# A hybrid decoder step: weight panels loaded from another queue, evacuation order, score pairs and chunk slots

## The chip, the cores and the metric

The kernel runs on one core of one Trainium2 chip. The metric is the device time of one execution in microseconds (us); times before and after are medians of runs on the same chip. Engines are named as in the profile: PE is TensorE, DVE is VectorE, ACT is ScalarE, POOL is GpSimd, SP is SyncE. A name with a q (SPq, ACTq) is that engine's sequencer, where DMAs are issued.

## What is computed

The reference is one layer of a decoder for a prompt of 512 rows and a sample of 8 x 4 rows, model width 1024, in fp32. Cut to what matters here:

```python
h = _rmsnorm(x, g_mix)
z = h @ w_in                       # u | v_A | q | k | v | gate_A | gate_B
u = gelu(u); va = _rmsnorm(gelu(va), g_v)
a = u * (tril(w_s) @ va + b_s)     # branch A, in chunks of 128 rows
q = _rotary(_rmsnorm(q, g_q), pos); k = _rotary(_rmsnorm(k, g_k), pos)
b, kv_states = mix_b(q, k, v)      # branch B: three groups of 8 heads, window and dilation
                                   # (128, 1), (512, 4), (2048, 16), combined by softmax weights
x = x + (sigmoid(gate_a) * (a @ w_oa) + sigmoid(gate_b) * (b @ w_ob)) @ w_o
x = x + square(relu(_rmsnorm(x, g_ffn) @ w_ff1)) @ w_ff2
x = x + sigmoid(_rmsnorm(x, g_ple) @ w_ple_gate) * (pe @ w_ple_proj)
```

The prompt attends to itself. The sample rows attend to key and value caches of 128, 512 and 1024 positions, and the shifted caches are outputs too.

## The kernel before

**Panels and units.** The weights come in panels of 1024 rows by 256 columns (1 MB; `oa` and `ob` are 512 by 512, `pj` 256 by 1024), listed in `PANELS`: for each of three groups q, k, v of two panels each, then `va`, `u`, `ga`, `oa`, `gb`, `ob`, `wo`, `pj`; the feed-forward panels and the last gate follow in loops that the change does not touch. A panel is computed in units, listed in `UNITS`, and slot s is the turn of unit s on every engine. The natural kinds (q, k, v, va) have three units, two of 256 prompt rows and a short one for the sample; their unit u writes bank u % 3 of `gm`. The other kinds have units of 128 output columns (two to a panel, four for `oa` and `ob`) and use two banks of `gm` in turn.

**Splitting.** Each fp32 product is three matmuls of high and low parts. A panel lands in `w_raw` in two halves; ScalarE casts each half to `w_hi` (`split_hi`, L610), VectorE subtracts to get `w_lo` (`split_lo`, L1331), and TensorE starts a panel when both are done. `w_hi` and `w_lo` have two buffers, `w_raw` has one, so the load of a panel waits for `w_lo_done` of the panel before it. In slot (p, 0), the first of panel p, panel p + 1 is split.

**Order on the engines.** Every engine runs its own loop over the slots, in order. ScalarE's slot: the samples' squares, `split_hi` in slot (p, 0), `evacuate` (it waits for the unit's end and copies `gm` out), the copies of transposes that TensorE made in this slot's turn (`take_transposes`), the exponentials of the score pieces, and the copy of an output (`take_output`). VectorE's slot: for the kinds that aren't natural `split_lo` first; then the special steps of single slots, the work on the unit (rotation of heads, gelu), the maxima of scores (`take_scores`), for natural kinds `split_lo`, and the chunks. TensorE runs a unit and between its matmuls the small steps that the plan lists for the slot before (transposes, scores, values). SyncE's loop issues the panel loads (L494, at each slot (p, 0) the load of p + 1), the chunk loads of the first two groups (L506), the queries (L515), and the values' way back (L553).

**Score pieces.** The prompt's attention is cut into 32 pieces, `PIECES`; 16 are of the first group, 8 of each other. Pieces for which `paired` holds are done two at a time, one in the bank `psS` and one in bank 3 of `gm`; the others one at a time in `psS`. ScalarE writes the next piece's mask into a bank behind the exponential there (L907).

**Chunks.** The sample's attention runs on VectorE over 86 chunks of the caches, in a ring of 5 buffers (`kv`): a chunk of keys is multiplied by the queries and reduced, a chunk of values is multiplied by the weights and added. The string `CHUNKS_IN_SLOT` says how many chunks VectorE takes in each slot. A chunk load waits until the chunk five before it is used; GpSimd issues those of the third group (L1836). When the last chunks are done a few small steps follow: `den_all` on VectorE, the product `ds` on TensorE, `acc_ready` on VectorE, the product `sb` on TensorE, whose copies `ob` needs.

Of the kernel before, what the change touches and what calls it, by code (L numbers as in the profile page):

```python
# [38 lines left out]
PANELS = []  # L39
# [7 lines left out]
P_FF = len(PANELS)  # L47
NATURAL = ("k", "q", "v", "va")
COLS = {"oa": 512, "ob": 512, "pj": 1024}
# [28 lines left out]
def panel_end(p):  # L78

    if p < P_FF:  # L80
        return max(u for u in range(U_FF) if UNITS[u][0] == p) + 1
    return U_FF + 2 * (p - P_FF + 1)
# [14 lines left out]
PIECES = [(0, 2 * c + x, b) for c in range(H // 2) for b in range(2) for x in range(2)] + [(1, h, 0) for h in range(H)] + [(2, h, 0) for h in range(H)]  # L97
# [3 lines left out]

def paired(j):

    return PIECES[j][0] < 2


def score_bank(j):
# [10 lines left out]
for _g in range(NG):  # L118
    for _kind in ("keys", "values"):
        CHUNKS += [(_kind, _g, _j, 2) for _j in range(0, KEYS[_g], 2)] + [(_kind, _g, KEYS[_g], 1)]  # L120
NCH = len(CHUNKS)
RING = 5
CHUNKS_IN_SLOT = ("000000000002112112101102101102213212102102012101112212"
                  "002113222110020112010100121222200000000000")
CHUNKS_AT = {_s: int(_n) for _s, _n in enumerate(CHUNKS_IN_SLOT)}
CH_SLOT = [_s for _s in sorted(CHUNKS_AT) for _ in range(CHUNKS_AT[_s])]
assert len(CH_SLOT) == NCH, (len(CH_SLOT), NCH)
# [26 lines left out]
def _plan_tjobs():  # L154
    n = 0
    order = []
    for s in range(SLOTS):
        if s >= 2 and UNITS[s - 2][1] in ("k", "q") and UNITS[s - 2][4] < 2:
            order.append((s, ("qk", s - 2)))
        if s - 1 in S_AT:  # L160
            order.append((s, ("pt", S_AT[s - 1])))
        if s == 53:
            order.append((s, ("ws",)))
        if s == 65:
            order += [(s, ("mix", g)) for g in range(4)] + [(s, ("mixs",))]
        if s == KEYS_END[2] + 1:
            order.append((s, ("m1",)))
        if s == KEYS_END[2] + 3:
            order.append((s, ("m2",)))
        if s == KEYS_END[2] + 5:  # L170
            order.append((s, ("ds",)))
        if s == VALUES_END + 1:
            order.append((s, ("sb",)))
        if s == 77:
            order += [(s, ("bt", c)) for c in range(4)]
        if 88 <= s < 96:
            order.append((s, ("x", s - 88)))
        if s == 95:
            order.append((s, ("xs",)))
        if 96 <= s < 98:  # L180
            order.append((s, ("p", s - 96)))
        if s == 98:
            order.append((s, ("ps",)))
    order += [(SLOTS, ("y", m)) for m in range(KD)]
    for s, job in order:
        TJOBS.setdefault(s, []).append(job)
        TINDEX[job] = n
        n += 1
# [38 lines left out]
def build(nc, t):  # L227

    ctx = ExitStack()
    with ctx:  # L230
# [255 lines left out]
        def _(sp):  # L486
            def load_panel(p, j=None, pp=None):

                pp = p if pp is None else pp
                for hh in range(2):  # L490
                    if not (isinstance(pp, int) and pp == 0):
                        sp.wait_ge(w_lo_done, 2 * (pp - 1) + hh + 1)
                    nk = 1024 // (256 if j is not None or p >= P_PG else COLS.get(PANELS[p][0], 256))
                    sp.dma_start(w_raw[:, hh].rearrange("p (k n) -> p k n", k=nk), wview(p, hh, j)).then_inc(w_landed[hh], 16)  # L494
# [31 lines left out]
                sp.dma_start(dst[:], t[name].partition_broadcast(128)).then_inc(const_in, 16)  # L526
            for s in range(SLOTS):
                p, kind, g, i, sub = UNITS[s]
                if sub == 0 and p + 1 < len(PANELS):
                    load_panel(p + 1)  # L530
                if s == 0:
                    for i, name in ((1, "g_ffn"), (2, "g_ple")):
                        sp.dma_start(gcol[:, i], t[name].rearrange("(k p) -> p k", p=128),
                                     allow_slow_non_contiguous=True).then_inc(const_in, 16)

                if s == 4:
                    sp.wait_ge(h_lo_done, KD + 1)
                    for n in range(RING):
                        load_chunk(n)
                if s == 10:  # L540
                    load_queries(0)
                for g in range(1, NG):
                    if s == max(KEYS_END[g - 1] + 3, UNIT["q", (g, 1, 2)] + 6):
                        load_queries(g)
                for n in range(RING, NCH):
                    if s == CH_SLOT[n - RING] + 3 and CHUNKS[n][1] < 2:
                        load_chunk(n)
                if s in V_BACK:
                    g = V_BACK[s]
                    sp.wait_ge(v_stored[g], V_STORES[g])  # L550
                    src = t[f"kvp{g}"][1].rearrange("(n a) (h d) -> n a h d", a=4, d=HD)
                    for a in range(4):
                        sp.dma_start(V[g % 2][:, a, :, 0:HD], src[:, a]).then_inc(v_residues, 16)  # L553
                if s == 50:
                    sp.wait_ge(pv_ready, 24)
                    sp.wait_ge(o_moved, 256)
                    sp.wait_ge(v_stored[1], V_STORES[1])
                    sp.dma_start(gv_b[:], t["g_v"].partition_broadcast(128)).then_inc(const2_in, 16)
                    sp.dma_start(bs_b[:], t["b_s"].partition_broadcast(128)).then_inc(const2_in, 16)
                    sp.dma_start(fold[:], t["c_fold"]).then_inc(const2_in, 16)  # L560
                    sp.dma_start(ws_nat[:], t["w_s"].rearrange("g t s -> t g s")).then_inc(const2_in, 16)
                    sp.dma_start(same_b, t["c_same"]).then_inc(const2_in, 16)
                if s == 57:
                    sp.wait_ge(t_out, TINDEX[("ws",)] + 1)
                    for b in range(NB):
                        sp.dma_start(wsT4[T * b:T * b + T], wsT[0:T, :, 0:T]).then_inc(ws_rows, 16)
                if s == 86:
                    sp.wait_ge(values_used, kind_count(NCH - 1))
                    sp.dma_start(xn[:], t["x_prompt"].rearrange("(b p) d -> p b d", p=128)).then_inc(x2_in, 16)
                    sp.dma_start(xs[:], t["x_sample"]).then_inc(x2_in, 16)  # L570
                    sp.wait_ge(t_ready, TINDEX[("sb",)] + 1)
                    sp.dma_start(pn[:], t["p_prompt"].rearrange("(b p) d -> p b d", p=128)).then_inc(p_in, 16)
                    sp.dma_start(pns[:], t["p_sample"]).then_inc(p_in, 16)
# [22 lines left out]
        def _(act):  # L596
# [7 lines left out]
            def split_hi(pp, r, free):  # L604

                for hh in range(2):
                    act.wait_ge(w_landed[hh], (pp + 1) * 16)
                    if hh == 0 and free is not None:
                        act.wait_ge(unit_ready, free)
                    nc.scalar.copy(w_hi[:, r, hh * 1024:(hh + 1) * 1024], w_raw[:, hh]).then_inc(w_hi_done, 1)  # L610

            def stage_slot(u):

# [247 lines left out]
            for s in range(SLOTS):  # L861
# [2 lines left out]
                    square_samples(s - 1)  # L864
                if s >= 2 and UNITS[s - 2][1] in ("k", "q") and UNITS[s - 2][4] == 2:
                    store_sample_heads(s - 2)
                if sub == 0:
                    split_hi(p + 1, (p + 1) % 2, panel_end(p - 1) if p >= 1 else None)
                if s - 1 in MERGED:
                    merged_hi(MERGED[s - 1])  # L870
                if s >= 1 and UNITS[s - 1][1] in ("va", "u"):
# [1 line left out]
                if s >= 1 and UNITS[s - 1][4] == 2 and UNITS[s - 1][1] == "v":  # L873
                    act.wait_ge(unit_out, s)
                evacuate(s)
                if kind == "pj":
                    if sub == 0:
                        act.wait_ge(unit_ready, UNIT["wo", 7] + 1)
                    gained_hi(0, sub, zc(UNIT["wo", sub]))
# [11 lines left out]
                for job in SJOBS.get(s, []):  # L891
                    j = job[1]
# [425 lines left out]
        def _(dve):  # L1318
# [259 lines left out]
            for s in range(SLOTS):  # L1578
# [80 lines left out]
                if s == KEYS_END[2] + 5:  # L1659
                    dve.wait_ge(top_exp, 1)  # L1660
                    vec.tensor_tensor(sm[:, 2], sm[:, 2], sm[:, 5], ALU.mult).then_inc(den_all, 1)
                if s == VALUES_END + 1:
                    dve.wait_ge(t_out, TINDEX[("ds",)] + 1)
                    link(vec.reciprocal(sm[:, 6], sm[:, 6]))
                    link(vec.tensor_tensor(sm[:, 5], sm[:, 5], sm[:, 6], ALU.mult))
                    dve.wait_ge(values_used, kind_count(NCH - 1))
                    link(vec.tensor_tensor(acc[:, 0], acc[:, 0], acc[:, 1], ALU.add))
                    vec.tensor_tensor(acc[:, 0].rearrange("p (h d) -> p h d", d=HD), acc[:, 0].rearrange("p (h d) -> p h d", d=HD),
                                      bc(sm[:, 5], 2, HD), ALU.mult).then_inc(acc_ready, 1)
                if s == VALUES_END + 2:  # L1670
                    dve.wait_ge(t_out, TINDEX[("sb",)] + 1)
                    vec.tensor_tensor(x2_lo[:, 4:8, SEQ:NT], sq[:, 0, 0:4 * NS].rearrange("p (c n) -> p c n", c=4),
                                      x2_hi[:, 4:8, SEQ:NT].bitcast(F32), ALU.subtract).then_inc(ab_lo, 1)
# [344 lines left out]
```

## Time and profile before

| | us |
|---|---|
| median of 3 runs | 1116.49 |
| lowest and highest | 1113.86, 1116.92 |
| the profiled execution | 1118.78 |
| its span, first to last instruction | 1117.2 |
| PE busy, share of the span | 1061.9, 95% |
| DVE busy | 709.4, 64% |
| ACT busy | 430.3, 39% |
| POOL busy | 251.3, 22% |
| mean granted TensorE clock | 0.98 |

The profile is of one execution, so single rows are read against its own span. The slots run up to about 665 us; the feed-forward loops and the last gate fill the rest. The share of busy time is a mean over stages with different limits, so a stage is read by its own stretch. A wait that the profile puts down to an engine is put down to what came last; "idle" behind a row is the time that its engine stood still just before it, and the arrow names what ended that.

### The profile page before, as it was taken

Reading aid. Unit: us, or ns where it says so; the run is one execution under the profiler, and the core shown is the slowest. Engines: PE = TensorE matmul, PEld = TensorE weight load, DVE = VectorE, ACT = ScalarE, POOL = GpSimd, SP = SyncE. Lnnn points to the kernel's source line nnn. Section 1 sums busy time; section 2 is a strip of 40 time slices with the busy share of each in tenths; the row PEclk is TensorE's granted clock in tenths of the full one; section 3 lists DMA queues with packets and bytes.
Section 4 is the critical chain, followed back from the end, with each engine's and each line's share of the span. In section 5 each row is a group of like instructions: output and inputs, shape, how many; then the busy total and the mean of one; then the engine's idle time right before and its main releaser. Section 6 shows DMA issues by size and latency. Waiting matters only on the chain.

```text
span 1117.2 us, 21085 instructions
## 1 busy us (share of the span) xinstructions
PE 1061.9 (95%) x8508; PEld 1045.8 (94%) x8508; DVE 709.4 (64%) x917; ACT 430.3 (39%) x737; POOL 251.3 (22%) x390
## 2 busy tenths in 40 slices
PE   8989889998997899899899999999999999999997
PEld 8989889998997799899899989999999999999996
DVE  5679687997987688798945354444444444435552
ACT  5341555536523554324245453322321331233331
POOL 2441233124420005575600210010010011012300
PEclk9999999999998899899899999999999999999998
DMA  6646445677677646475762235555656546645512
GB/s 192 209 131 234 170 138 188 219 229 208 201 240 220 196 152 212 140 210 150 219 211 95 76 114 174 183 178 191 193 164 194 194 159 203 200 160 171 175 51 81
DMA packets 130703, 196.18 MB, mean 176 GB/s; under 512 B 32080, under 2 KB 108144, under 8 KB 128832
## 3 DMA queue, kind: packets, MB, share of 16 engines
q1 hardware_dynamic: 105680, 122.46, 34.8%
q0 software_dynamic: 10816, 64.36, 18.0%
q10 hardware_dynamic: 14128, 8.26, 2.5%
q8 instruction: 55, 0.90, 0.3%
q14 instruction: 24, 0.20, 0.1%
HBM read 186.07 MB, written 62.00 MB: 222 GB/s over the span
## 4 chain that ended last, share of the span: by engine, by line
PE 60%; DVE 14%; DMA 8%; issue 5%; SPq 5%; POOL 4%; ACT 4%; ACTq 0%; DVEq 0%; POOLq 0%
PE gm L1054 55%; DMA w_raw<-in_w_in 5%; SPq L506 3%; DVE w_lo L1331 3%; POOL kv L1836 2%; DVE kv L1459 2%; DMA out_kvp<-V 1%; POOL st L1878 1%; ACT prob L900 1%; DVE st L1353 1%; DVE kv L1500 1%; DVE fin L1373 1%; ACT w_hi L610 1%; DVE acc L1506 1%; SPq L553 1%
## 5 line engine op out<-in xcount | busy, mean ns | idle before, releaser
L1054 PE MATMUL gm<-h_hi,w_hi 128*128 128x272 f32 x1088 | 229.5, 292 | 3.5 <-issue 1.8
L1054 PE MATMUL gm<-h_hi,w_lo 128*128 128x272 f32 x1088 | 226.5, 290 | 0.0
L1054 PE MATMUL gm<-h_lo,w_hi 128*128 128x272 f32 x1088 | 225.7, 289 | 0.0
L610 ACT CAST w_hi<-w_raw 128x1024 fp32r<-128x1024 f32 x150 | 150.9, 1045 | 186.4 <-PE gm L1054 116.5
L1331 DVE TENSOR_TENSOR w_lo<-w_raw,w_hi 128x1024 fp32r<-128x1024 f32 x150 | 177.9, 1227 | 35.8 <-ACT w_hi L610 33.6
L1030 PE MATMUL gm<-w_hi,h_hi 128*128 128x256 f32 x640 | 187.9, 294 | 6.6 <-issue 5.7
L1031 PE MATMUL gm<-w_hi,h_lo 128*128 128x256 f32 x640 | 181.4, 283 | 0.0
L1032 PE MATMUL gm<-w_lo,h_hi 128*128 128x256 f32 x640 | 180.7, 282 | 0.0
L1054 PEld LDWEIGHTS gm<-h_hi,w_hi 128*128 128x128 f32 x1088 | 172.1, 190 | 4.6 <-issue 3.9
L1054 PEld LDWEIGHTS gm<-h_lo,w_hi 128*128 128x128 f32 x1088 | 172.2, 190 | 0.0
L1054 PEld LDWEIGHTS gm<-h_hi,w_lo 128*128 128x128 f32 x1088 | 171.3, 190 | 0.0
L1054 PE MATMUL gm<-x_hi,w_hi 128*128 128x272 f32 x640 | 134.2, 291 | 4.5 <-DVE x_lo L1626 4.5
L1054 PE MATMUL gm<-x_hi,w_lo 128*128 128x272 f32 x640 | 133.2, 290 | 0.0
L1054 PE MATMUL gm<-x_lo,w_hi 128*128 128x272 f32 x640 | 132.7, 289 | 0.0
L1030 PEld LDWEIGHTS gm<-w_hi,h_hi 128*128 128x128 f32 x640 | 121.3, 189 | 10.2 <-issue 8.7
L1032 PEld LDWEIGHTS gm<-w_lo,h_hi 128*128 128x128 f32 x640 | 121.9, 190 | 0.0
L1031 PEld LDWEIGHTS gm<-w_hi,h_lo 128*128 128x128 f32 x640 | 121.3, 190 | 0.0
L1825 POOL DMA_DIRECT2D out_kvs<-in_cache_kv_w x64 | 34.5, 540 | 382.3 <-PE gm L1054 337.8
L1054 PEld LDWEIGHTS gm<-x_hi,w_hi 128*128 128x128 f32 x640 | 101.4, 190 | 4.7 <-issue 4.7
L1541 DVE TENSOR_TENSOR z<-gm,rb 128x544 f32<-128x544 f32 x40 | 29.0, 724 | 117.9 <-PE gm L1054 117.9
L1054 PEld LDWEIGHTS gm<-x_lo,w_hi 128*128 128x128 f32 x640 | 101.4, 190 | 0.0
L1054 PEld LDWEIGHTS gm<-x_hi,w_lo 128*128 128x128 f32 x640 | 100.6, 190 | 0.0
(264 smaller groups left out, 1488.9 us busy)
## 6 DMA issues: line engine op xcount, KB each, us to landing
w_raw<-in_w_ff SPq DMA_DIRECT2D x64, 512.0 KB, 5.2
out_kvs<-in_cache_kv_w POOLq DMA_DIRECT2D x64, 510.0 KB, 4.2
w_raw<-in_w_in SPq DMA_DIRECT2D x60, 512.0 KB, 6.6
kv<-in_cache_kv_w SPq DMA_DIRECT2D x128, 128.0 KB
kv<-in_cache_kv_w SPq DMA_DIRECT2D x64, 256.0 KB
out_kvs<-in_cache_kv_w POOLq DMA_DIRECT2D x32, 508.0 KB, 4.8
kv<-in_cache_kv_w POOLq DMA_DIRECT2D x128, 64.0 KB, 3.6
w_raw<-in_w_o SPq DMA_DIRECT2D x8, 512.0 KB, 4.3
```

Source lines behind the costliest of these rows:

```text
L506: sp.dma_start(dst, src).then_inc(chunk_landed[n % RING], 16)
L553: sp.dma_start(V[g % 2][:, a, :, 0:HD], src[:, a]).then_inc(v_residues, 16)
L610: nc.scalar.copy(w_hi[:, r, hh * 1024:(hh + 1) * 1024], w_raw[:, hh]).then_inc(w_hi_done, 1)
L1030: nc.tensor.matmul(out, lh, wh, start=k == 0, stop=False)
L1031: nc.tensor.matmul(out, ll, wh, start=False, stop=False)
L1032: last = nc.tensor.matmul(out, lh, wl, start=False, stop=k == KD - 1)
L1054: last = nc.tensor.matmul(gm[:, 2 * b2 + half, 0:HALF], w, x[:, k0 + k, half * HALF:(half + 1) * HALF], start=first, stop=end)
L1331: vec.tensor_tensor(w_lo[:, r, cols], w_raw[:, hh], w_hi[:, r, cols].bitcast(F32), ALU.subtract).then_inc(w_lo_done, 1)
L1459: link(vec.tensor_tensor(c, c, bc(Qb[:], 1, nk), ALU.mult))
L1541: vec.tensor_tensor(z[:, r].rearrange("p (n c) -> p n c", n=2), gm[:, 2 * b2:2 * b2 + 2, 0:HALF], rb[:].rearrange("p (n c) -> p n c", n=2) ...
L1825: pool.dma_start(dst, src).then_inc(cache_copied, 16)
L1836: pool.dma_start(dst, src).then_inc(late_landed[n % RING], 16)
```

## The change

The loads of panels 2 to 38 move from SyncE to ScalarE: a new `load_weights` is called in slot (p, 1) for panel p + 2, behind that slot's `evacuate`; it waits for `w_lo_done` of panel p + 1. SyncE keeps panels 0 and 1 and all panels from the feed-forward on. In natural kinds ScalarE's `evacuate` goes ahead of `split_hi`; in the others the order stays. `paired` now holds for pieces 24 to 29 too. The first five chunk loads go out one at a time in slots 4 to 8, each when the unit before the last is done, instead of all in slot 4. `CHUNKS_IN_SLOT` is changed in 20 places, so that for one the second group's keys end in slot 55 instead of 53 and its values in 68 instead of 67; the last chunk stays in slot 84. `ds`, `sb` and VectorE's two steps around them come one slot later each.

```diff
@@ paired, the chunks' slots, the plan of transposes
-    return PIECES[j][0] < 2
+    return j < 30
...
-CHUNKS_IN_SLOT = ("000000000002112112101102101102213212102102012101112212"
-                  "002113222110020112010100121222200000000000")
+CHUNKS_IN_SLOT = ("000000000101112112101102011102212213002102012101112112"
+                  "111113122110031112020000120313200000000000")
...
-        if s == KEYS_END[2] + 5:
+        if s == VALUES_END + 1:
             order.append((s, ("ds",)))
-        if s == VALUES_END + 1:
+        if s == VALUES_END + 2:
             order.append((s, ("sb",)))
@@ SyncE
-                if sub == 0 and p + 1 < len(PANELS):
-                    load_panel(p + 1)
+                if s == 0:
+                    load_panel(1)
...
                 if s == 4:
                     sp.wait_ge(h_lo_done, KD + 1)
-                    for n in range(RING):
-                        load_chunk(n)
+                if 4 <= s < 4 + RING:
+                    sp.wait_ge(unit_ready, s - 1)
+                    load_chunk(s - 4)
@@ ScalarE
+            def load_weights(p):
+
+                for hh in range(2):
+                    act.wait_ge(w_lo_done, 2 * (p - 1) + hh + 1)
+                    nk = 1024 // COLS.get(PANELS[p][0], 256)
+                    act.dma_start(w_raw[:, hh].rearrange("p (k n) -> p k n", k=nk), wview(p, hh)).then_inc(w_landed[hh], 16)
...
-                if sub == 0:
-                    split_hi(p + 1, (p + 1) % 2, panel_end(p - 1) if p >= 1 else None)
+                if sub == 0 and kind not in NATURAL:
+                    split_hi(p + 1, (p + 1) % 2, panel_end(p - 1))
...
                 evacuate(s)
+                if sub == 0 and kind in NATURAL:
+                    split_hi(p + 1, (p + 1) % 2, panel_end(p - 1) if p >= 1 else None)
+                if sub == 1 and p + 2 < P_FF:
+                    load_weights(p + 2)
@@ VectorE
-                if s == VALUES_END + 1:
+                if s == VALUES_END + 2:
                     dve.wait_ge(t_out, TINDEX[("ds",)] + 1)
...
-                if s == VALUES_END + 2:
+                if s == VALUES_END + 3:
                     dve.wait_ge(t_out, TINDEX[("sb",)] + 1)
```

## Rows read from the trace of the kernel before

**Rows 1.** Busy time by stretches: width, then PE, PEld, DVE, ACT, POOL, clock, DMA.

```profile
28.00:84.00 56.00, 53.08 (x451) 52.86 (x450) 39.27 (x82) 22.79 (x38) 23.61 (x25) 1.00 0.53 169
84.00:140.00 56.00, 52.47 (x436) 50.82 (x435) 45.68 (x58) 21.12 (x39) 10.44 (x15) 0.97 0.59 202
140.00:252.00 112.00, 106.19 (x935) 102.70 (x934) 99.62 (x146) 56.33 (x121) 25.43 (x29) 1.00 0.62 194
252.00:336.00 84.00, 77.94 (x657) 76.31 (x656) 71.63 (x105) 39.70 (x83) 33.14 (x43) 0.98 0.70 216
336.00:420.00 84.00, 71.91 (x535) 69.16 (x536) 63.09 (x76) 41.23 (x92) 2.72 (x5) 0.92 0.62 189
420.00:476.00 56.00, 49.62 (x369) 49.06 (x368) 45.73 (x55) 21.86 (x40) 31.04 (x52) 0.91 0.61 181
476.00:560.00 84.00, 79.87 (x611) 78.90 (x610) 76.33 (x79) 27.87 (x41) 53.30 (x100) 0.96 0.67 192
560.00:665.00 105.00, 103.46 (x833) 102.81 (x831) 48.77 (x61) 52.15 (x82) 13.19 (x13) 1.00 0.37 117
```

**Rows 2.** The same view, one short stretch behind a wait.

```profile
122.60:126.00 3.40, 3.39 (x17) 3.02 (x16) 3.37 (x5) 2.89 (x7) 0.00 (x0) 0.51 0.73 222
```

**Rows 3.** Waits of PE over the span: total us, times, longest.

```profile
PE psT L1146 <- ACT prob L900: 11.3, 5, 3.4
PE psS L1208 <- ACT psS L907: 10.4, 2, 6.6
...
PE gm L1054 <- DVE x_lo L1626: 4.5, 1, 4.5
PE psT L1159 <- DVE sm L1661: 3.4, 1, 3.4
```

**Rows 4.** Waits of ACT, 28 to 560.

```profile
ACT w_hi L610 <- DMA w_raw<-in_w_in: 67.2, 25, 8.9
```

**Rows 5.** SyncE's queue in order of time: start, us, what it issued.

```profile
31.46 14.20 SPq L506 DMA_DIRECT2D kv<-in_cache_kv_w  x20
...
106.45 0.98 SPq L494 DMA_DIRECT2D w_raw<-in_w_in  x2
...
367.34 1.06 SPq L494 DMA_DIRECT2D w_raw<-in_w_in  x2
```

**Rows 6.** ScalarE in order of time, slot 54.

```profile
351.11 1.04 ACT L610 CAST w_hi<-w_raw 128x1024 fp32r<-128x1024 f32 x1 [3.60 <-DMA w_raw<-in_w_in]
...
355.73 0.59 ACT L907 CAST psS<-masks 128x512 f32<-128x512 bf16 x1
```

**Rows 7.** TensorE in order of time: a pair of pieces (first, last of 16), a single.

```profile
260.33 0.37 PE L1208 MATMUL psS<-kT,qT 64*128 64x128 f32 x1
...
261.22 0.27 PE L1208 MATMUL gm<-kT,qT 64*128 64x128 f32 x1
...
392.96 1.16 PE L1208 MATMUL psS<-kT,qT 64*128 64x128 f32 x8
```

**Rows 8.** ScalarE in order of time: evacuations in an `oa` and a `ga` panel.

```profile
477.12 0.61 ACT L689 COPY z<-gm 128x544 f32<-128x544 f32 x1 [2.39 <-PE gm L1054]
...
501.17 0.63 ACT L682 ACTIVATE tha<-gm 128x544 f32<-128x544 f32 x1 [5.39 <-PE gm L1054]
```

**Rows 9.** Panel loads of L494, 476 to 560: issue to landing.

```profile
DMA to landing us min/median/max: 3.8/6.0/7.5
```

**Rows 10.** The costliest groups of the page: busy, mean ns, idle before.

```profile
L610 ACT CAST w_hi<-w_raw 128x1024 fp32r<-128x1024 f32 x150 | 150.9, 1045 | 186.4 <-PE gm L1054 116.5
L1331 DVE TENSOR_TENSOR w_lo<-w_raw,w_hi 128x1024 fp32r<-128x1024 f32 x150 | 177.9, 1227 | 35.8 <-ACT w_hi L610 33.6
```

**Rows 11.** VectorE in order of time, `acc_ready`'s chain.

```profile
556.67 0.20 DVE L1664 RECIPROCAL sm<-sm 128x8 f32<-128x8 f32 x1
...
557.82 0.69 DVE L1668 TENSOR_TENSOR acc<-acc,sm 128x512 f32<-128x512 f32 x1
```

**Rows 12.** Panel loads of L494, 84 to 336: issue times in ns, then landing.

```profile
L494 SPq DMA_DIRECT2D w_raw<-in_w_in x28: 368/440/2950, 90.2 to 335.9; - x28
...
DMA to landing us min/median/max: 4.1/7.9/15.2
```

## Prediction

> **What bounds the kernel now.** I read the busy time by stretches first [rows 1]. TensorE is busy nearly everywhere, so what can be had is where it idles or runs at the lower of its two clock levels. Idle time of a stretch is its width less PE's busy time; what the clock costs is about the width times (1 - PEclk). From 28 to 560 us the idle times are 2.9, 3.5, 5.8, 6.1, 12.1, 6.4 and 4.1, together 40.9 us, and the clock's shares 0, 1.7, 0, 1.7, 6.7, 5.0 and 3.4, together 18.5 us. That is a pool of 59.4 us. Behind it, from 560 to 665, 1.5 us are idle, and the later work is not touched. The clock's share hangs on the idle time: after a wait for exponentials the granted clock was 0.51, the level of 1.2 GHz, for 3.4 us with 17 matmuls, 5 per us [rows 2], where 140 to 252 at the full level has 935 in 112 us, 8.3 per us [rows 1].
>
> Then I read who ended TensorE's waits [rows 3]: ScalarE's exponentials (11.3 us), ScalarE's next mask in the score bank (10.4), the low part of branch A's result (4.5), and VectorE's small sums for the samples (3.4). ScalarE in turn is held by one thing above all: it waits 67.2 us, 25 times, for weight panels [rows 4], and while it does it evacuates nothing, since `split_hi` stands ahead of `evacuate`. The panels are late because SyncE's queue is in order and their loads stand behind others': 20 chunk DMAs ran from 31.46 to 45.66 before a panel could go, and the panel loads of 106.45 and 367.34 came after other chunks' waits too [rows 5].
>
> VectorE is second. In 84 to 336 it is busy 45.68 + 99.62 + 71.63 = 216.9 of 252 us, 86%; the densest stretch of the table is 476 to 560, 76.33 of 84, 91% [rows 1]. I use 91% as a ceiling below.
>
> **The change part by part.** The profiled execution took 1118.8 (span 1117.2), 2.3 over the median of 1116.5. The sum is made against its span and then taken off the median.
>
> *First chunks one by one.* The 14.2 us block of 20 chunk DMAs [rows 5] goes out in five pieces, each behind a unit, and panels don't queue behind them. The only idle time in 28 to 84 is 2.9 us [rows 1], TensorE's wait for the panel that did. Gain 2.9. The five new waits on SyncE hold up only the queries, which are due later than slot 8; if they are late, VectorE's first chunks slip, and the cover is its idle time in 28 to 84 (39.27 busy of 56) [rows 1].
>
> *84 to 336: panels from ScalarE's queue, evacuation first.* A panel's load is now issued in the second unit of the panel two before it, behind that unit's evacuation and a wait for `w_lo_done`. In the natural panels SyncE would issue it at about that time if it were free, so SyncE's lateness is what goes. Evacuating first takes two casts of 1.04 us [rows 6] out of the way from a unit's end to VectorE's work on it. The pool here is 3.5 + 5.8 + 6.1 idle and 3.4 of clock, 18.8. VectorE is late next: 216.9 us of work at 91% need 238.4, so 13.6 at most. I take 12, between 4 (a third of the pool: only lateness as plain as that of rows 5) and 13.6, nearer the upper end because rows 4 has a late panel in 25 cases. SyncE loses waits. ScalarE gains one, for `w_lo`; behind it stand copies of transposes and exponentials of the same slot, and the exponentials need maxima that stand behind the same `w_lo` on VectorE anyhow. The Trainium skill (DMA: Bandwidth & Descriptors, Queues, rings and completion order) says that each DMA engine takes turns between the queues, a packet at a time. By that rule a panel on its own queue passes chunks issued before it, and this term would be at its upper end; no row here has a panel on another queue than SyncE's, so the sum does not use it.
>
> *336 to 420: scores in pairs.* Today each of eight pieces waits for a mask that ScalarE writes after the exponential of the piece before; the mask of 355.73 was that late because ScalarE sat until 351.11 for a panel [rows 6]. With six pieces in three pairs on two banks, three score passes go. A single of 8 matmuls took 1.16 us, a pair of 16 from 260.33 to 261.49 also 1.16, since its halves run beside each other [rows 7]: 3 x 1.1 = 3.3 of TensorE's own work. The pool is 12.1 + 6.7 + 3.3 = 22.1; VectorE's 63.1 us at 91% need 69.3 of 84, so 14.7 at most. I take 13.5, between 6 and 14.7. What it adds is a mask in the `gm` bank, which natural units leave free.
>
> *420 to 476.* The load issued in slot 63 leaves later than today, while ScalarE is full of `va`'s squares, and the wait for branch A's low part (4.5) stays. No row shows the delay; I bound it by nothing and by two landings of 7.5 in place of 6.0 [rows 9] with a cast and a subtraction (2.3) [rows 10], 5.3. I take 2, as the medians of two landings add nothing. Loss 2.
>
> *Panels in blocks of two units (u, ga, gb, wo).* Here `split_hi` stays ahead of the evacuation, and the load is issued only once the last unit of the panel before is evacuated. Two units last 12.0 (5.39 + 0.63 each) [rows 8]. In them must fit: evacuation 0.63, issue 0.37, landing L, a cast 1.05 and a subtraction 1.23 [rows 10], which is 3.3 + L. With L = 6.0, the median of 476 to 560, that is 9.3, hidden with 2.7 to spare; with 7.5, the longest there [rows 9], it is too. Cost 0; if that cover is gone, L - 8.7 in each of 13 panels.
>
> *oa01 and ob00.* Units of 3.0 (2.39 + 0.61) [rows 8], and ScalarE waits for the next panel's landing before it evacuates the first. TensorE needs that bank after two units, 6.0. ScalarE is ready after 0.63 + 0.37 + 6.0 + 1.05 + 0.61 = 8.7. A new stall of 2.7 each, between 0.5 (L = 3.8) and 4.2 (L = 7.5): loss 5.4.
>
> *`ds` and `sb` a slot later.* TensorE's 3.4 us for VectorE's small sums [rows 3] go, and the clock's 3.4 of 476 to 560 [rows 1]: gain 6.8. But `acc_ready` now stands behind `split_lo` of a two-unit panel on VectorE: 9.3 after the panel's start, plus its own chain from 556.67 to 558.51 [rows 11], 11.1. TensorE comes to `sb` in the middle of the second unit, at 9.0. A new wait of 2.1, between 0 and 3.6.
>
> *ScalarE's issues.* 37 panels, two DMAs each of 0.37 to 0.44 [rows 12], some 30 us on an engine that is busy 56.33 of 112 us at its densest [rows 1]. Mostly its idle time hides them; in about 12 natural panels ScalarE may be the late one, 0.8 each, so between 0 and 9.6. I take 2, nearer to nothing, as idle is half of its time.
>
> Sum: 2.9 + 12 + 13.5 - 2 + 6.8 - 5.4 - 2.1 - 2 = 23.7. The profiled execution would take 1118.8 - 23.7 = 1095.1, the median 1116.5 - 23.7 = 1092.8. I predict 1093; the terms' bounds, added in squares, give 1087 to 1107 for this case.
>
> **The rivals.** *Landings come no sooner.* The DMA engines are 59 to 70% busy in 84 to 336 [rows 1], and one landing took 15.2 us [rows 12]. If that is their load and not the place in SyncE's queue, panels leave earlier and land when they did: 12 falls to 4 and 13.5 to 6, and the time is 1116.5 - 8.2 = 1108. Against it: 476 to 560 has a median landing of 6.0 [rows 9] at a DMA share of 0.67 [rows 1], and 84 to 336, with the key chunks on the same queue, 7.9 [rows 12]. The Trainium skill (DMA: Bandwidth & Descriptors, Issuing engines are not separate DMA queues) speaks for this rival: whoever issues them, DMAs share the same 16 engines, and spreading saves only issue time. By that rule 1108 is the result; the trace agrees with it only as far as the late issues of rows 5 are issue time.
>
> *VectorE is the bound already.* If it can't go over its 86% of 84 to 336, the 12 is nothing, and in 336 to 420 its 63.1 need 73.3, so 10.7 instead of 13.5: 23.7 - 14.8 = 8.9, and the time is 1108 too. Against it: it waits in order for ScalarE's evacuations, and those come sooner.
>
> *Slower: ScalarE held by landings.* In two-unit panels the load leaves about a unit later than from SyncE, and ScalarE and VectorE stand in order behind it. From L = 8.7 each of 13 panels stalls TensorE, and `oa01`, `ob00` and `sb` grow with L at once. The gains are gone where 13 (L - 8.7) + 3 (L - 6.0) = 23.7, at L = 9.7. At L = 10.5 the loss is 36.9 and the time 1116.5 + 13.2 = 1130. For it: landings up to 15.2 [rows 12]. Against it: none over 7.5 in 476 to 560 [rows 9].
>
> *All of the pool.* If VectorE reaches 93% in 84 to 336 and none of the new stalls appears: 18.8 + 16 + 2.9 + 6.8 = 44.5, which gives 1072.
>
> **How the numbers follow.** Forecast 0.51; landings no sooner 0.14; VectorE the bound 0.16; slower 0.14; all of the pool 0.05. About 0.3%, 3.4 us, is what a measurement of this kernel can tell from no change. The forecast, the best case and 0.26 of the two middling rivals lie below 1113: faster 0.82. The other 0.04 of those and 0.02 of the slower case lie within 0.3%: same 0.06. Slower is 0.12. The range goes from 1078, between the forecast's low end and the best case, to 1114, which takes in both middling rivals; it leaves out the slower case and a little below, under 2 in 10.
>
> **What would show it.** Right: no wait of TensorE near 60 us; ScalarE's 67 us for panels mostly gone before slot 60; no wait on the mask in the score bank; no wait on the small sums. New, as costed: waits of 2 to 3 us at the third units of `oa01` and `ob00` and of about 2 at `sb`. Wrong: panels landing over 8.7 after 400 us, with TensorE waiting for `w_lo` at the start of two-unit panels; or landings of 84 to 336 still near 8 with ScalarE waiting for them; or VectorE at 91% there with TensorE waiting on it at less gain than 13.

## The result and the profile after

The changed kernel takes 1110.5 us (median of 20 runs, 1105.0 to 1115.9) against 1116.9 for the kernel before (median of 20 runs beside it): a ratio of 0.9944, 95% interval 0.9926 to 0.9962. That is 6.4 us faster, where 23.7 were forecast. The profiled execution took 1115.9 with a span of 1114.3, so it is one of the longer ones, 5.4 over its median, and by the two profiles alone the gain is 2.9; rows are read against that span.

The same stretches as in [rows 1], after the change (width, PE, PEld, DVE, ACT, POOL, clock, DMA share, GB/s):

```profile
28.00:84.00 56.00, 56.00 (x478) 56.00 (x477) 41.17 (x82) 23.27 (x39) 23.39 (x28) 1.00 0.55 180
84.00:140.00 56.00, 45.81 (x375) 44.82 (x374) 42.70 (x54) 18.38 (x35) 8.59 (x12) 0.88 0.56 189
140.00:252.00 112.00, 107.91 (x945) 105.16 (x944) 97.53 (x144) 58.86 (x124) 25.43 (x30) 0.98 0.62 197
252.00:336.00 84.00, 79.10 (x680) 77.50 (x678) 70.56 (x103) 39.41 (x84) 32.83 (x43) 1.00 0.66 212
336.00:420.00 84.00, 73.76 (x581) 72.21 (x582) 69.68 (x81) 44.97 (x101) 2.51 (x5) 0.90 0.63 197
420.00:476.00 56.00, 49.42 (x367) 48.86 (x366) 46.68 (x55) 21.16 (x34) 27.91 (x49) 0.91 0.54 165
476.00:560.00 84.00, 77.77 (x601) 76.53 (x600) 72.33 (x73) 26.88 (x40) 55.48 (x104) 0.98 0.66 193
```

28 to 84 has no idle time left. But 84 to 140 has 10.2 us of it where before had 3.5, and its clock fell from 0.97 to 0.88. 336 to 420 still idles 10.2 at a clock of 0.90. The five largest waits of TensorE (28 to 600; total us, times, longest), to set beside [rows 3]:

```profile
PE psT L1158 <- ACT prob L912: 13.3, 3, 10.1
PE gm L1066 <- DVE z L1416: 6.5, 1, 6.5
PE gm L1042 <- issue: 6.5, 2, 5.6
PE gm L1066 <- ACT z L697: 4.7, 2, 3.3
PE gm L1066 <- DVE x_lo L1638: 4.6, 1, 4.6
```

The wait on the mask in the score bank is gone and so is the one on the small sums. In their place there is a wait of 10.1 us on an exponential, one of 6.5 on the samples' join `z` on VectorE, and one of 5.6 at a panel's start (339.7 us). Here is the first, on ScalarE in order of time:

```profile
99.90 0.39 ACTq L673 DMA_DIRECT2D out_kvp<-V  x1
100.33 1.49 ACTq L618 DMA_DIRECT2D w_raw<-in_w_in  x2
...
107.35 0.58 ACT L650 COPY z<-gm 128x512 f32<-128x512 f32 x1
117.94 1.04 ACT L611 CAST w_hi<-w_raw 128x1024 fp32r<-128x1024 f32 x1 [10.01 <-DMA w_raw<-in_w_in]
123.11 1.04 ACT L611 CAST w_hi<-w_raw 128x1024 fp32r<-128x1024 f32 x1 [4.12 <-DMA w_raw<-in_w_in]
124.06 0.83 ACT L912 ACTIVATE prob<-psS,O_blk 128x256 f32<-128x256 f32 x2
```

The panel's load left at 100.33, 6 us sooner than the one of [rows 5], yet ScalarE has its first half at 117.9 and its second at 123.1. The exponentials of the slot stand behind the split, so TensorE got its `prob` only at 125.0. SyncE meanwhile, with no panels to wait for, issues chunk loads alone. The view merges 40 of them; the last 32 go out from 89.3 to 112.7 us with no pause over 0.6:

```profile
74.41 38.31 SPq L506 DMA_DIRECT2D kv<-in_cache_kv_w  x40
```

And this is what the DMA queues moved from 110 to 122 us (queue: packets, MB, share of the 16 engines; q1 is SyncE's, q10 ScalarE's):

```profile
q1 hardware_dynamic: 477, 1.55, 32.0%
q0 software_dynamic: 32, 0.52, 12.0%
q10 hardware_dynamic: 489, 0.48, 11.4%
```

Nearly the same number of packets, but the panel's are 1 KB (a row of 256 columns) and the chunks' 3.2 KB on average, so the panel got a quarter of the two queues' bytes. That is the late rest of the panel. Each half reports its landing by 16 semaphore events, and in the trace 8 of them come by 105.8 us (second half 107.7) and the other 8 from 113.7 to 117.9 (120.3 to 123.1). The landings of panels became, for 84 to 336 (to set beside [rows 12]) and for 336 to 420:

```profile
L618 ACTq DMA_DIRECT2D w_raw<-in_w_in x26: 374/540/2442, 87.1 to 322.0; - x26
DMA to landing us min/median/max: 3.7/7.0/21.9
...
L618 ACTq DMA_DIRECT2D w_raw<-in_w_in x8: 374/449/711, 339.8 to 403.5; - x8
DMA to landing us min/median/max: 6.3/8.1/13.2
```

From 84 to 336 the median fell a little, from 7.9 to 7.0, and the longest grew from 15.2 to 21.9. From 336 to 420 before had a median of 5.1 and 15.2 at the longest, so there the median grew. The time is lost above all where a long landing met a slot with exponentials or a panel's start right behind it: 7.6 us at unit 20 and 7.4 at unit 54.

### The profile page after: what moved, and what is told of

It reads as the page before. It is cut to its first block, busy times and chain, and to the rows that moved or that the text cites. A ratio compares the mean times of both kernels' runs of the same rounds, so it can differ in the third digit from the quotient of the medians.

```text
span 1114.3 us, 21086 instructions
## 1 busy us (share of the span) xinstructions
PE 1056.8 (95%) x8507; PEld 1043.2 (94%) x8508; DVE 710.2 (64%) x917; ACT 430.8 (39%) x737; POOL 249.0 (22%) x390
## 3 DMA queue, kind: packets, MB, share of 16 engines
q0 software_dynamic: 10816, 64.36, 17.7%
## 4 chain that ended last, share of the span: by engine, by line
PE 70%; DVE 11%; DMA 7%; issue 4%; ACT 4%; POOL 2%; ACTq 1%; SPq 0%; DVEq 0%; POOLq 0%
PE gm L1066 52%; DMA w_raw<-in_w_in 6%; PE gm L1042 4%; PE gm L1043 4%; PE gm L1044 4%; DVE kv L1471 2%; DVE kv L1512 1%; DVE w_lo L1343 1%; POOL st L1890 1%; ACT prob L912 1%; DVE acc L1518 1%; PE psS L1220 1%; PE gm L1050 1%; PE gm L1051 1%; PE psT L1150 1%
## 5 line engine op out<-in xcount | busy, mean ns | idle before, releaser
L1066 PE MATMUL gm<-x_hi,w_hi 128*128 128x272 f32 x640 | 134.8, 292 | 10.1 <-ACT z L697 4.7
L1553 DVE TENSOR_TENSOR z<-gm,rb 128x544 f32<-128x544 f32 x40 | 29.0, 724 | 117.9 <-PE gm L1066 117.9
```

Of the source, the lines that this page charges most:

```text
L1066: last = nc.tensor.matmul(gm[:, 2 * b2 + half, 0:HALF], w, x[:, k0 + k, half * HALF:(half + 1) * HALF], start=first, stop=end)
L1553: vec.tensor_tensor(z[:, r].rearrange("p (n c) -> p n c", n=2), gm[:, 2 * b2:2 * b2 + 2, 0:HALF], rb[:].rearrange("p (n c) -> p n c", n=2) ...
```

## The experiments

To place the time, the end of a unit in one trace is subtracted from its end in the trace of before, both counted from the end of unit 0. Each row is one execution. What a kernel is ahead of before, in us, at the end of some units (negative: behind):

| kernel | 9 | 20 | 53 | 63 | 75 | 79 | 85 | 91 |
|---|---|---|---|---|---|---|---|---|
| the changed kernel | 3.2 | -3.8 | 1.0 | 5.7 | 5.6 | -0.2 | 6.5 | 2.8 |
| e1, loads back on SyncE | 3.2 | 7.6 | 15.7 | 20.1 | 21.6 | 17.6 | 24.1 | 21.9 |
| e2, before + queue | -6.2 | -6.3 | -13.3 | -12.6 | -12.9 | -15.5 | -17.3 | -17.8 |
| e5, before + evacuation | 3.2 | 7.6 | 14.5 | 15.7 | 17.5 | 17.5 | 17.9 | 17.9 |
| e7, before + slots | 3.2 | 6.2 | 6.2 | 6.4 | 9.1 | 3.0 | 6.2 | 6.2 |
| e10, e1 with a quarter of the chunks' bytes | 3.2 | 7.6 | 17.1 | 30.7 | 33.7 | 27.1 | 34.1 | 31.9 |
| e11, e1 without pairs | 3.2 | 7.6 | 16.0 | 20.0 | 22.5 | 16.3 | 22.8 | 20.9 |
| e12, e5 with `ds` later | 3.2 | 7.6 | 14.4 | 16.8 | 16.4 | 16.4 | 22.9 | 20.3 |

Unit 9 is the first behind the first chunk loads, 20 is the short unit of the seventh panel (`q102`: kind q, group 1, first panel, third unit), 53 the last of the values, 63 the last of `u`, 75 the last before `oa01`, 79 its last, 85 the unit of `ds`, 91 the last of `ob00`.

**e1: the changed kernel with the loads back on SyncE.**

```diff
-                if s == 0:
-                    load_panel(1)
+                if sub == 0 and p + 1 < len(PANELS):
+                    load_panel(p + 1)
...
-                if sub == 1 and p + 2 < P_FF:
-                    load_weights(p + 2)
```

> The changed kernel with only the panel loads put back on SyncE's queue (issued in slot (p, 0) for p + 1, as before); evacuation order, pairs, chunk slots and the later ds stay. Theory S (a panel on ScalarE's queue shares the 16 DMA engines, packet by packet, with a backlog of chunk loads on SyncE's queue and so lands late): the three landings of 14 to 22 us in the changed kernel (panels used in units 20, 54 and 60) go, with them about 7.6 + 7.4 + 6.2 = 21 us of lateness at those units, of which some comes back as late issues as before; 1095 to 1104 us. Theory D (the move of the loads was worth something and the other parts, pairs, evacuation and slots, gained less than costed): it is slower than the changed kernel, 1112 to 1118 us. In both, the waits of 5.7 us in oa01 and 2.7 us at ob00 are gone.

Measured: 1094.0 us, ratio to before 0.9805 (0.9774 to 0.9836). It undoes the part that the change is named after, and is 16.5 us faster than the changed kernel by the medians (15.5 by the two ratios). Its first stretches have nothing left to idle for:

```profile
84.00:140.00 56.00, 55.93 (x487) 54.77 (x487) 52.82 (x70) 23.90 (x46) 13.23 (x16) 1.00 0.68 228
140.00:252.00 112.00, 109.85 (x974) 106.88 (x974) 100.17 (x145) 63.41 (x136) 28.96 (x37) 1.00 0.65 204
```

Both theories had the waits in `oa01` and at `ob00` gone, and that was wrong: the kernel loses 4.0 us between units 75 and 79 here too. So the queue is not all of that loss. The table places the rest: with the chunks' old slots (e5, e12) nothing is lost there, with the new slots alone (e7) 6.1.

**e2: the kernel before with the move of the loads alone** (`load_weights` added and called as in the change, SyncE's `load_panel(1)` only at slot 0).

> The kernel before with only the panel loads moved to ScalarE's queue; the five first chunks still go out together in slot 4, the evacuation still stands behind the split. Theory S: landings of 14 to 22 us in 84 to 420 as in the changed kernel, and a longer time than before: 1120 to 1135 us. Theory D: landings of 84 to 336 have a median under 7.9 us, none over 15, and the time is 1105 to 1112 us, about the whole of what the change brought.

Measured: 1142.1 us, ratio 1.0251 (1.0216 to 1.0287), slower even than theory S had it. The panels' load of slot 4 met the block of 20 chunk DMAs and cost 9.3 us by unit 8; TensorE waited for `w_lo` three times:

```profile
PE gm L1039 <- DVE w_lo L1340: 16.8, 3, 7.5
```

Theory D, that the queue brought what gain there was, falls. But late landings are not the whole loss: from 84 to 336 they are about as in before (median 5.9, longest 15.7). At unit 36 alone 10.7 us go, because ScalarE stood at a panel's issue itself for 9.0 us from 234.0 on, though `w_lo_done` had come at 230.7. Stores of V were still on its queue, 256 bytes a packet, in equal number with the chunks' (from 238 to 242 us 227 packets to 228). TensorE then waited 8.4 us for ScalarE's `O_blk`. No panel's issue takes over 2.5 us in the changed kernel.

**e3: chunk loads held until the panel has landed.**

```diff
                     if s == CH_SLOT[n - RING] + 3 and CHUNKS[n][1] < 2:
+                        fp, _, _, _, fs_ = UNITS[CH_SLOT[n - RING] + 1]
+                        sp.wait_ge(w_landed[1], 16 * min(fp + (3 if fs_ else 2), P_FF))
                         load_chunk(n)
```

> The changed kernel with one more wait in SyncE's queue: a chunk load goes out only once the panel that ScalarE has last asked for has landed, so that chunks and panels share the DMA engines less. Theory S: no panel of 84 to 420 lands later than 10 us after its issue, the waits of TensorE at about 125, 340 and 384 us go or halve, and the time falls by 8 to 18 us to 1093 to 1103, unless chunks then come late to VectorE (its waits on kv would show it, and the time would be 1105 to 1115). Theory C (the panels are late because of what stands ahead of them on ScalarE's own queue, stores of V and late issues): landings and time stay within 3 us of the changed kernel's 1110.

Measured: 1116.1 us, ratio 1.0006 (0.9989 to 1.0023). The panel that unit 20 waited behind still landed 12.5 and 14.1 us after its issue, since the chunks issued before it were still under way, and the chunks that waited were now late themselves (VectorE's waits):

```profile
DVE kv L1514 <- DMA kv<-in_cache_kv_w: 13.4, 6, 6.0
...
DVE kv L1473 <- DMA kv<-in_cache_kv_w: 6.4, 5, 2.9
```

The time lies above every range given. It tells S from C no further: the hold-up only moved, and this wait in SyncE's order gained nothing.

**m1: the landing by itself.** One execution of loads alone, with nothing computed: nine chunks as in the kernel on SyncE's queue, a panel loaded beside them (two of the stretches):

```diff
+            for n in range(9):
+                for tt in range(T):
+                    sp.dma_start(*chunk0(n, tt))
...
+            for hh in range(2):
+                act.dma_start(*panel(hh))
```

> Loads only; the whole computation is left out. Six stretches one after another: nine chunks of the first group alone; a panel alone on ScalarE's queue; the panel on ScalarE's queue beside nine chunks on SyncE's; the panel on SyncE's queue behind the first three of nine chunks; the panel on ScalarE's queue beside the same chunks cut into pieces of about 1 KB; beside second-group chunks (2 KB rows); beside loads of the same size and row length from 128 consecutive rows. Theory S (the DMA engines take one packet of each queue in turn, so a panel of 1 KB packets gets a quarter of the bytes beside 4 KB packets): alone 4 to 6 us; beside 4 KB packets 12 to 20; beside 1 KB pieces about half of that, 6 to 10; beside 2 KB rows in between; behind three chunks on one queue about 8 + 4 = 12, with both halves close together. Rival (the engines share by bytes, the load alone counts): beside 4 KB packets and beside 1 KB pieces the same landing within 2 us.

Measured, each time the two halves of one panel: alone (L533), on ScalarE's queue beside chunks of 4 KB rows (L538), on SyncE's queue behind three of nine chunks (L504), on ScalarE's beside loads of 2 KB rows from 128 consecutive rows (L554):

```profile
L533 ACTq DMA_DIRECT2D w_raw<-in_w_in x2: 409/470/531, 27.9 to 28.4; - x2
DMA to landing us min/median/max: 3.6/4.1/4.6
...
L538 ACTq DMA_DIRECT2D w_raw<-in_w_in x2: 374/458/542, 36.1 to 36.5; - x2
DMA to landing us min/median/max: 5.8/8.5/11.3
...
L504 SPq DMA_DIRECT2D w_raw<-in_w_in x2: 452/474/497, 70.4 to 70.9; - x2
DMA to landing us min/median/max: 5.6/6.2/6.9
...
L554 ACTq DMA_DIRECT2D w_raw<-in_w_in x2: 417/482/547, 219.1 to 219.5; - x2
DMA to landing us min/median/max: 9.1/10.9/12.7
```

On its own queue the second half lands after 11.3 us, on SyncE's after 6.9, alone after 4.6. Beside second-group chunks (L549, rows of 2 KB too) it was 7.7 and 13.5, and there the queues' packets were again equal in number (196 to 203 us):

```profile
q1 hardware_dynamic: 487, 0.94, 36.4%
q10 hardware_dynamic: 484, 0.47, 21.2%
```

Beside the loads from consecutive rows (L554) it was 687 and 686 (225 to 230 us), and beside the 4 KB rows (L538) 189 and 182 (42 to 46), 0.62 against 0.18 MB. The equal turns belong to the later part of a landing: in the four us before, 38 to 42, the panel had 854 packets and the chunks 111.

The 12 us that I expected behind three chunks was wrong: on SyncE those chunks cost time ahead of the panel's issue, 8.0 us for twelve DMAs, and little after it. Counted from the first chunk's issue, the panel was in after 15.4 us on SyncE's queue and after 14.8 on its own, so m1 shows the longer landing and not that the queue of its own costs time; that is e1's part. The stretch with 1 KB pieces (3.8 and 5.5 us) decides nothing, as loads that small left no backlog (a DMA share of 0.18 from 101 to 183 us). That the shares go by packet rests on the counts of packets, in m1 and in the changed kernel.

**e9 and e10: chunk loads at a quarter of their bytes, with either queue.**

```diff
                 for dst, src in chunk_loads(n):
+                    if n >= RING and nk == 2:
+                        dst, src = (dst[:, 0:1, 0:256], src[:, :, 0:1, 0:256]) if g == 0 else (dst[:, 0:128], src[:, :, 0:128])
                     sp.dma_start(dst, src).then_inc(chunk_landed[n % RING], 16)
```

> The changed kernel, with the chunk loads on SyncE's queue (first two groups, from the sixth chunk on) cut to a quarter of their columns; three quarters of these cache rows are left out of the sample's attention. Order, waits and number of DMAs stay. Theory S (the panels on ScalarE's queue are late because they take turns with the chunks' packets): the panels used at units 20 and 54 land in under 9 us instead of 16 to 22, TensorE's waits of 10 us at 125 and of 5.6 us at 340 go, and the time is 1090 to 1100 us. Theory C (they are late because of V's stores ahead of them on their own queue): 1106 to 1112 us.

> The same cut of the chunk loads with the panel loads back on SyncE's queue: the control, with the same part of the cache rows left out. Theory S: the two queues then hardly differ, and this is within 5 us of the run with the loads on ScalarE's queue, while at full chunks they are 16.5 us apart (1110.5 and 1094.0). If the queue itself is worse whatever the chunks are, this is 10 us or more below it. By itself: 1086 to 1094 us, since the loads that SyncE issues behind chunks leave sooner.

Measured: 1090.1 us with the loads on ScalarE's queue and 1086.9 on SyncE's, ratios 0.9772 (0.9739 to 0.9806) and 0.9743 (0.9713 to 0.9773). The order, the waits and V's stores are those of the changed kernel, and 20.4 us are gone; of the 16.5 between the queues 3.2 are left. With SyncE's queue the smaller chunks bring 7.1 by themselves (1094.0 to 1086.9), so some 13 of the 20.4 are what chunks and panels cost each other across the two queues. Landings with ScalarE's queue, 84 to 336:

```profile
L620 ACTq DMA_DIRECT2D w_raw<-in_w_in x30: 374/549/2402, 88.1 to 332.4; - x30
DMA to landing us min/median/max: 3.5/5.5/7.7
```

Theory C falls: V's stores ahead of the panel don't by themselves make it late. The chunks' bytes do. Beside full chunks the stores do take turns: from 104 to 111 us in the changed kernel 250 of ScalarE's packets were V's pieces of 256 bytes. What that costs was not run apart.

**e4 and e11: the pairs, alone and taken away from e1** (`paired(j)` as `j < 30` on the kernel before; as `PIECES[j][0] < 2` on e1).

> The kernel before with only pieces 24 to 29 done in pairs. By the forecast's own sum three score passes of 1.1 us go and the waits of TensorE on the mask in the score bank (10.4 us, 2 times) with them; the late panels stay. If the pairs alone are worth what was forecast for 336 to 420: 1116.9 - 13.5 = 1103 us. If the stretch is set by the panel's landing and the mask wait only moves to it (gm <- w_hi or psT <- prob): 1110 to 1117 us.

> The kernel with the loads back on SyncE, and pieces 24 to 29 again one at a time. Theory V (what the pairs gain up to the samples' join is taken back there, since VectorE is the late one): 1093 to 1097 us. If the pairs are worth what the forecast gave 336 to 420 once no panel is late: 1100 to 1107 us.

Measured: e4 1113.7 us, ratio 0.9987 (0.9969 to 1.0004); e11 1094.5, ratio 0.9803 (0.9772 to 0.9834) beside e1's 0.9805. The pairs are worth nothing that can be measured, on either base. TensorE's waits show where the gain goes: first before (336 to 402 us), then e4 (336 to 402), then e11 and e1 (336 to 385):

```profile
PE psS L1208 <- ACT psS L907: 10.4, 2, 6.6
PE gm L1054 <- DVE z L1404: 1.7, 1, 1.7
```

```profile
PE gm L1054 <- DVE z L1404: 9.2, 1, 9.2
PE psT L1146 <- ACT prob L900: 5.3, 1, 5.3
PE psO L1225 <- ACT O L818: 2.7, 1, 2.7
```

```profile
PE psS L1218 <- ACT psS L917: 5.6, 2, 5.4
PE gm L1064 <- DVE z L1414: 2.9, 1, 2.9
```

```profile
PE gm L1064 <- DVE z L1414: 8.0, 1, 8.0
PE psT L1156 <- ACT prob L910: 5.2, 1, 5.2
```

The wait on the mask becomes one for an exponential, nearly as long (e11 5.4, e1 5.2). TensorE then comes 2.0 us sooner to the first unit of `u` (362.4 against 364.4), and there it waits for VectorE's join of `va012`'s samples, which reads the bank that the unit needs; that join is 3.1 us later in e1 (370.3 against 367.3). In e11 the waits are 8.5 us, in e1 13.2, and at unit 63 the two are level.

**e8: two chunks out of VectorE's queue ahead of that join, on e1.**

```diff
-                  "111113122110031112020000120313200000000000")
+                  "111003122111131112020000120313200000000000")
```

> The kernel with the loads back on SyncE, and two chunks of VectorE moved from slots 57 and 58 to 65 and 66, out of the queue ahead of the samples' join in slot 59, for which TensorE waits 8.0 us at 370 us. Theory V (VectorE's queue ahead of that join is what took back what the pairs gained): the wait falls by up to 2 x 2.45 = 4.9 us, and with it 2 to 5 us of the time: 1089 to 1092 us. Theory P (the join is late because the panel and the exponentials before it are): the wait stays within 1 us, and the time within 1.5 us of 1094, or longer by what the two chunks cost later.

Measured: 1094.4 us, ratio 0.9812 (0.9781 to 0.9842), the same as e1. Yet the wait did fall, from 8.0 to 5.7, and at unit 63 this kernel is 23.7 us ahead where e1 is 20.1, at unit 71 26.7. By unit 79 it is back to 16.2. VectorE pays later, in 420 to 476 at 97% busy:

```profile
420.00:476.00 56.00, 51.24 (x383) 50.60 (x383) 54.40 (x53) 17.29 (x24) 38.68 (x73) 0.94 0.61 173
```

So theory V holds for the wait and not for the time. Theory P had named a later cost of the two chunks, and it is there: what TensorE gains from 336 to 476 it gives back by the end of `oa01`.

**e5, e7, e12: the other parts alone on the kernel before.** e5 moves `evacuate` ahead of `split_hi` in natural kinds, e7 has the chunks' new slots and the first five one by one, e12 is e5 with `ds`, `sb` and their steps one slot later.

> The kernel before with only the evacuation of natural units put ahead of the split. With the loads back on SyncE the changed kernel gained 12 us from 84 to 336 us; the question is from what. Theory E (the evacuation order brings it, since ScalarE no longer holds a unit's evacuation while it waits for a panel): 1104 to 1110 us. Theory K (the chunks' new slots bring it): 1113 to 1118 us here.

> The kernel before with only the chunks' new slots and the first five chunk loads one by one. Both theories: 3 us from the first chunks (unit 9). Theory K (the new slots bring the 12 us of 84 to 336): 1099 to 1105 us. Theory E (the evacuation order brings them): 1110 to 1115 us.

> The kernel before with two parts of the change alone: natural units evacuated ahead of the split, and ds, sb and VectorE's steps around them one slot later. Loads stay on SyncE's queue, chunks in their old slots, third-group pieces one at a time. If these two carry what is good in the change and add up: 1099.0 - 6.7 at the unit of the small sums, plus 0 to 2 of new waits at sb = 1092 to 1094 us, the same as with pairs and slots beside them (1094.0). If pairs, slots and the first chunks bring something of their own on this base: 1097 us or more.

Measured: e5 1099.0 us, ratio 0.9849 (0.9816 to 0.9881), more than theory E had; e7 1107.4, 0.9919 (0.9888 to 0.9949), between the two theories; e12 1098.2, 0.9818 (0.9789 to 0.9847) against the 1092 to 1094 expected if the two parts were all. The order of two steps on ScalarE alone is worth 17.7 us, nearly three times the whole change. ScalarE's wait for panels, against [rows 4], in e5:

```profile
ACT w_hi L610 <- DMA w_raw<-in_w_in: 32.0, 17, 7.3
```

In the changed kernel it is 63.1, in e2 67.0, in e1 33.3. The slots gain 9 alone (6.2 in the profiled execution). Whether they add anything to the evacuation is open: e12's expectation reads 1097 or more as a yes, but the intervals of e12, e11 and e1 overlap. That e12 gains on e5 shows only in the trace, 22.9 ahead at unit 85 against 17.9, of which 2.6 go again by unit 91.

## Why the prediction was right or wrong

It had the sign, but the changed kernel gained 6.4 us for 23.7, so the forecast was wrong. Its 1110.5 lies above the 1087 to 1107 of the forecast's own case, in the part of the range that was there for the rivals. That e1's 21.7 comes near 23.7 is chance: e1 lacks the move of the loads, and from unit 53 to 63 it gains 4.4 where 13.5 were forecast.

- **First chunks, 2.9.** Measured 3.2 at unit 9. The size is right, but the term isn't the part's own: e5, with the block still in place, gains the same 3.2 there. Two parts removed one wait.
- **84 to 336, 12: the step that failed.** From unit 9 to 53 the changed kernel lost 2.2. The forecast saw ScalarE wait 67.2 us for panels [rows 4] and laid the wait to SyncE's order. From 84 to 336 ScalarE still waits 33.3 us for panels, in before 43.7, so the move took away little of it. That ScalarE waits was not the cost; what stood behind it was, the unit's evacuation. Evacuating first gives 11.3 there with the loads on SyncE (e5; e1 12.5), close to the forecast's 12, for the other of its two reasons, which it had priced at two casts. The queue takes all of it away: by unit 53 e1 is 15.7 - 1.0 = 14.7 ahead of the changed kernel.
- **Below the lower bound.** I took 4 as the least, "a third of the pool"; a third of that pool of 18.8 is 6.3, so the 4 has no working behind it. The landing of a panel on another queue was in no row, and bounding it by the landings of SyncE's queue excluded a loss without a reason. [rows 5] had 20 chunk DMAs at once, so the collision partner was in sight. The Trainium skill (DMA: Bandwidth & Descriptors, Queues, rings and completion order) has the engines take turns packet by packet, and I read "passes chunks issued before it" from it; 477 and 489 packets agree with the rule and show what follows: equal turns with 1 KB against 3.2 KB packets give a panel the smaller share. With the chunks at a quarter of their bytes the queue's loss is all but gone (e9, e10).
- **336 to 420, 13.5: wrong too.** Measured 4.7 (unit 53 to 63), and the pairs' part of it is nothing (e4, e11). The stretch was capped by VectorE's total there, but what binds is the order: the samples' join on VectorE, and the exponentials behind the split. With the chunks at a quarter of their bytes 13.2 and 13.6 are gained there (e9, e10), where e1's wait of 5.2 for an exponential is gone and the one of 8.0 for the join falls to 6.5, so late panels bind there too.
- **420 to 476, -2; two-unit panels, 0.** Measured -0.1 from unit 63 to 75, within the bounds. The rule L - 8.7 held in the one case that it decided: a landing of 10.2 gave a wait of 2.0 for `w_lo` at 434 us, where it has 1.5.
- **`oa01`, `ob00`, -5.4.** Measured -5.8 and -1.6. The sum is near, but `oa01` is over its bound of 4.2, and the reason is only partly right. The queue alone loses 2.6 in `oa01` (e2), as forecast; the new chunk slots, which the forecast had at nothing there, lose 6.1 alone (e7) and 4.0 in e1. With them SyncE waits longer for VectorE's `w_lo`: in e1 the next load leaves 1.1 us ahead of the first unit of `oa01`, in before 5.0. `ob00` came with the later `ds`: e12 loses 1.7 there, e5 and e7 nothing.
- **`ds` +6.8, `sb` -2.1.** Measured +6.6 at unit 85, then -1.2 at unit 86, where the panel starts 1.8 late, and -0.9 at `sb`'s unit.
- **VectorE's ceiling of 91%.** It reached 94% in 84 to 140 (e1, 52.82 of 56) and 97% in e8.
- **The rivals.** "Landings come no sooner" and VectorE as the bound both had 1108, nearest in time; the first was nearest in cause, and the Trainium skill's section named there (DMA: Bandwidth & Descriptors, Issuing engines are not separate DMA queues) was the better guide. But the longest landings came later, not the same: by that section spreading saves issue time alone, and here it cost 16.5 us (e1). The slower rival had the right mechanism, ScalarE held by landings, and the wrong place: at natural panels with chunks under way, not at two-unit panels, whose landings from 430 us on stayed at 8.0 or under.

## What to carry to other kernels

A wait that a trace shows on an engine is worth what stands behind it in that engine's order, not its length: moving the short, ready step ahead of it gained more here than moving the transfer. Before a load goes to a queue of its own, look at what will be under way on the others at that moment and at whose packets are larger; in one queue it waits its turn once, in two it waits at every packet. And measure the parts one at a time: the five parts together came to 6 us, where one alone is worth 18 and another takes 16 away.

## What was not expected of the hardware

The second half of a panel (1 MB in 1 KB packets) landed 4.6 us after its issue alone, 6.9 behind chunks on the same queue and 11.3 beside them on another (m1); in the changed kernel, with V's stores ahead of it, 21.9. With chunk loads alone the DMA engines' mean share stayed at 0.52 (52 to 58 us of m1), though the loads followed each other without a gap:

```profile
q1 hardware_dynamic: 383, 1.26, 51.7%
```

The semaphore events of landings say more than the share. A chunk load of m1 raises its semaphore 9 times, once near its issue and 8 times as data lands; a panel's half does it 16 times, and so does a load from consecutive rows; beside those (L554) the queues' shares add up to over 100% (67.4 and 39.6, 225 to 230 us). That fits chunk loads that go over half of the engines. Then a panel's half has 8 shares on the other engines, where nothing stands in its way, as the 8 early and 8 late shares of the changed kernel's panel have it. Which engine a packet went over is not in the trace, and chunk loads laid over all sixteen were not run in the kernel.

TensorE's clock was granted at 0.50, the level of 1.2 GHz, around each of the three long waits; around the one that ended at 125.0 us for 13.7 us:

```profile
116.90:130.60 13.70, 5.56 (x27) 5.59 (x28) 7.39 (x10) 6.69 (x13) 1.42 (x2) 0.50 0.38 136
```
